# Sample latent attention: pages turned on VectorE in 32x32 blocks, scores over 32 rows in eight tiles

**Profiler page.** One profiled execution on the slowest core, in us unless ns is written; L12 is line 12 of the kernel. 1 busy time (PEld: TensorE's weight loads), 2 busy tenths in 40 slices (PEclk: granted clock), 3 DMA queues, 4 the chain that ended last, 5 costly groups with the idle time before them and its releaser, 6 DMA issues. The chain is left out here.

```text
span 1929.8 us, 46568 instructions
## 1 busy us (share of the span) xinstructions
PE 1852.8 (96%) x17736; PEld 1430.8 (74%) x17736; DVE 1071.8 (56%) x3017; ACT 890.7 (46%) x2042; POOL 419.4 (22%) x569
## 2 busy tenths in 40 slices
PE   7999999999999899999998799999999989999998
PEld 6988988767787666776776466666666668888886
DVE  5443443887744677777765455555556753333333
ACT  5332222888723555565555343444444543333432
POOL 0111101275021230232102222222222411121110
PEclk9999999999999999999999899999999989999999
DMA  8746554733476400121002797666784664444442
GB/s 296 178 101 136 124 106 110 236 112 124 123 201 186 147 23 18 48 78 29 27 18 97 211 256 249 212 221 225 224 248 154 214 185 144 136 126 125 141 136 68
DMA packets 293150, 279.46 MB, mean 145 GB/s; under 512 B 137528, under 2 KB 254600, under 8 KB 284040
## 3 DMA queue, kind: packets, MB, share of 16 engines
q1 hardware_dynamic: 274616, 184.51, 36.4%
q0 software_dynamic: 18352, 92.44, 13.5%
HBM read 212.99 MB, written 54.95 MB: 139 GB/s over the span
## 5 line engine op out<-in xcount | busy, mean ns | idle before, releaser
L104 PE MATMUL proj_acc<-proj_w_hi,proj_x_hi 128*128 128x512 f32 (+2 forms) x512 | 182.0, 356 | 11.7 <-DVE proj_x_lo L362 8.2
L105 PE MATMUL proj_acc<-proj_w_lo,proj_x_hi 128*128 128x512 f32 (+2 forms) x512 | 181.7, 355 | 0.0
L106 PE MATMUL proj_acc<-proj_w_hi,proj_x_lo 128*128 128x512 f32 (+2 forms) x512 | 181.4, 354 | 0.0
L1841 DVE CUSTOM_DVE_ANT_0 mla_probs<-mla_scores,keep_in_rms 128x512 f32<-128x512 f32 x192 | 124.8, 687 | 59.1 <-PE mla_scores L1715 58.8
L1791 ACT ACTIVATE mla_probs<-mla_probs,mla_bias 128x256 f32<-128x256 f32 (+15 forms) x128 | 152.9, 1196 | 8.2 <-DVE mla_bias L1845 7.0
L1715 PE MATMUL mla_scores<-prompt_kr_parts,mla_q_parts 64*128 64x512 f32 (+3 forms) x640 | 134.5, 366 | 0.0
L2201 PE MATMUL dec_scores<-dec_keysT,sample_q_lat 128*64 128x256 f32 x1024 | 125.0, 385 | 4.3 <-ACT dec_probs L2330 4.3
L2310 ACT ACTIVATE dec_keysT<-dec_turned 128x512 f32<-128x512 f32 (+1 forms) x160 | 89.4, 560 | 68.6 <-PE dec_turned L2157 61.0
L2316 ACT ACTIVATE dec_pT<-dec_outs 128x256 f32<-128x256 f32 x80 | 30.8, 385 | 192.1 <-PE dec_outs L2223 159.8
L104 PEld LDWEIGHTS proj_acc<-proj_w_hi,proj_x_hi 128*128 128x128 f32 x512 | 97.1, 190 | 23.1 <-issue 8.2
L2201 PEld LDWEIGHTS dec_scores<-dec_keysT,sample_q_lat 128*64 128x64 f32 x1024 | 75.2, 139 | 43.9 <-ACT dec_probs L2330 8.5
(11 more groups left out here) (448 smaller groups left out, 4665.4 us busy)
## 6 DMA issues: line engine op xcount, KB each, us to landing
featT<-proj_blocks SPq DMA_DIRECT2D x68, 180.0 KB, 4.9
win_v_tile<-wv_out SPq DMA_DIRECT2D x75, 128.0 KB
memory_x_raw<-in_xT SPq DMA_DIRECT2D x17, 512.0 KB, 5.5
proj_rows<-in_x SPq DMA_DIRECT2D x17, 512.0 KB, 4.0
late_ckv<-in_xT SPq DMA_DIRECT2D x17, 512.0 KB, 6.7
late_ckv<-in_x SPq DMA_DIRECT2D x17, 512.0 KB, 4.0
late_ckv<-late_ckv SPq DMA_DIRECT2D x264, 32.0 KB, 1.8
y_out<-host_buf POOLq DMA_DIRECT2D x16, 512.0 KB, 6.5
```

The costliest lines, as they stand in the source:

```text
L104: pe.matmul(out, lh, rh, start=start, stop=False)
L105: pe.matmul(out, lh, rl, start=False, stop=False)
L106: return pe.matmul(out, ll, rh, start=False, stop=stop)
L1841: dve.tensor_tensor_reduce(probs[:, u % 2, w, c * CH:c * CH + wide], scores[:, n % 3, 0:wide], add, -MLA_SCALE, -LOWEST, ALU.add, ALU.min, ...
```

**Timings so far.**

| what | value |
|---|---|
| time, median of 3 runs (lowest to highest) | 1924.63 us (1921.95 to 1934.67) |
| profiled execution: time, span | 1931.42 us, 1929.8 us |
| TensorE busy | 1852.8 us, 96% |
| TensorE weight loads busy | 1430.8 us, 74% |
| VectorE busy | 1071.8 us, 56% |
| ScalarE busy | 890.7 us, 46% |
| mean granted TensorE clock | 0.988 |
| transfers, mean | 145 GB/s |

**Computes.**

```python
def mla_sample(q_lat, q_rope, ckv_new, krope_new, ckv_past, krope_past):
    s_past = jnp.einsum('bthc,bkc->bhtk', q_lat, ckv_past) + jnp.einsum('bthr,bkr->bhtk', q_rope, krope_past)
    ...
    p, _ = masked_softmax_stats(jnp.concatenate([s_past, s_new], axis=-1) * MLA_SCALE, mask)
    return (jnp.einsum('bhtk,bkc->bthc', p[..., :P], ckv_past)
            + jnp.einsum('bhtk,bkc->bthc', p[..., P:], ckv_new))

def mixer_output(x, o_lat, o_b, o_c, gate, w_uv, w_out):
    ...
    return x + (o * jax.nn.silu(gate)) @ w_out
```

**Modification.** VectorE turns each group of a page in 32x32 blocks, as it did the rope keys, from the page to `keysT`, with no copy out of PSUM. The latent queries are stored to HBM once and loaded in four copies, one on each 32 partitions, so that the scores are sums over nine blocks of 32 columns (eight latent, one rope), each in eight tiles of 32 rows and 64 columns of TensorE. Two groups make one item with one maximum, one exponential, one turn of the probabilities in one copy by ScalarE, and one accumulation. The window and memory parts ride behind eight of the 32 pairs. Seven pages are kept ahead, not five. The window rows have one buffer, not two. In the output, the first tile's gated rows are turned by eight TensorE transposes into PSUM, not moved by transfers.

```diff
@@ class SampleState @@
-        self.q_rot = b.sb("q_rot", [P, 4, DEC_B, rows])
+        self.q_rot = b.sb("q_rot", [P, DEC_B, rows])
@@ def sample_attention @@
-    AHEAD = late.PAGES_AHEAD
+    NPAIR, PER_SAMPLE = NP // 2, NG // 2
+    AHEAD = 7
+    CB = KVL // UNIT
+    RIDES = {3: 0, 6: 1, 9: 2, 13: 3, 16: 4, 19: 5, 23: 6, 26: 7}
-    scores = b.ps("scores", [P, 2, 512])
-    turned = b.ps("turned", [P, 4, 512])
+    scores = b.ps("scores", [P, 4, 512])
+    p_turned = b.ps("p_turned", [P, 2, 512])
+    side = b.ps("side", [P, 512])
...
+        def load_queries(s):
+            if s >= 2:
+                sp.wait_ge(scores_done, NG * (s - 1))
+            src = io["q_lat"].rearrange("(k c) (s q) -> s c k q", c=UNIT, q=Q)[s]
+            for g in range(4):
+                sp.dma_start(q_quad[UNIT * g:UNIT * g + UNIT, s % 2, :, :], src).then_inc(q_loaded[s % 2], 16)
...
     def tensor(pe, output):
+        def score(n, i):
+            s, l = n // PER_SAMPLE, 2 * n + i
+            if i == 0:
+                if n:
+                    pe.wait_ge(exp_done, n)
+                if n % PER_SAMPLE == 0:
+                    pe.wait_ge(q_loaded[s % 2], 64 * (s // 2 + 1))
...
+            pe.wait_ge(k_turned, 3 * l + 3)
+            for k in range(CB + 1):
+                for h in range(2):
+                    for g in range(4):
+                        lanes = slice(UNIT * g, UNIT * g + UNIT)
+                        out = scores[h * Q:(h + 1) * Q, g, i * P:(i + 1) * P].rearrange("q (m t) -> q m t", t=UNIT)
+                        if k < CB:
+                            lhs = q_quad[lanes, s % 2, k, :]
+                            rhs = keysT[lanes, l % 2, h * HALF:(h + 1) * HALF, k * UNIT:(k + 1) * UNIT]
+                        else:
+                            lhs = q_rot[lanes, s, :]
+                            rhs = krT[lanes, l % 2, h * P:(h + 1) * P].rearrange("p (m t) -> p m t", t=UNIT)
+                        mm = pe.matmul(out, lhs, rhs, start=k == 0, stop=k == CB)
+            mm.then_inc(scores_done, 1)
...
+        for n in range(NPAIR):
+            s = rider_before(n)
+            score(n, 0)
+            if s is not None:
+                turn_rows_probs(n, s, 0)
+                score_rows(s, 1)
...
+            score(n, 1)
...
+            if s is not None:
+                turn_rows_probs(n, s, 1)
+                value_rows(n, s, 0)
+                value_rows(n, s, 1)
+            elif n:
                 value(n - 1)
...
+            turn_probs(n)
+            if n in RIDES:
+                turn_rows(RIDES[n], 0)
+                value(n)
+                turn_rows(RIDES[n], 1)
+                score_rows(RIDES[n], 0)
...
     def vector(dve, output):
+        def turn_keys(l, k):
+            if k == 0:
...
+                if l >= 2:
+                    dve.wait_ge(scores_done, l - 1)
+            if k < 2:
+                some = slice(k * HALF, (k + 1) * HALF)
+                dve.transpose(keysT[:, l % 2, some, :].rearrange("p m c -> p (m c)"), page_at(l)[:, some, :].rearrange("p m c -> p (m c)")).then_inc(k_turned, 1)
             else:
+                dve.transpose(krT[:, l % 2, :], kr[:, l % AHEAD, :] if l >= EARLY else host.pages_kr[l]).then_inc(k_turned, 1)
...
+            link(dve.tensor_reduce(gmax[:, u:u + 1], scores[:, :, 0:2 * P], AXY, ALU.max), max_done, n + 1)
...
+        for n in range(NPAIR):
+            s = rider_before(n)
+            ahead = n + 1 < NPAIR
+            if s is not None:
+                maxima_of_rows(s, 0)
+            if ahead:
+                turn_keys(2 * n + 2, 0)
+            if s is not None:
+                maxima_of_rows(s, 1)
+            if ahead:
+                turn_keys(2 * n + 2, 1)
...
             maxima(n)
...
+            if ahead:
+                turn_keys(2 * n + 2, 2)
+                turn_keys(2 * n + 3, 0)
+            if s is not None:
+                accumulate_rows(s, 0)
+            if ahead:
+                turn_keys(2 * n + 3, 1)
+                turn_keys(2 * n + 3, 2)
+            if s is not None:
+                accumulate_rows(s, 1)
+            elif n:
                 accumulate(n - 1)
...
@@ def output_projection @@
-        move_blocks(0)
...
+        def turn_first():
+            pe.wait_ge(gated_done, 2)
+            for j in range(DK):
+                mm = pe.transpose(y[:, j // 4, j % 4 * P:(j % 4 + 1) * P], blocks[:, j * P:(j + 1) * P], ident[:])
+            mm.then_inc(first_turned, 1)
```

More of the change, by code:

```diff
@@ L1923, in sample_attention @@
     WAYS = WIN_TILES * P // 2 + REST
[L1925 to L1945, removed]
+    MEM = slice(Q + W, Q + 2 * W)
     M = GK // P
@@ L1948, in sample_attention @@
     PG = GK // PAGE
+    CB = KVL // UNIT
+    LAST = DEC_B - 1
+    LEFT = LAST * PER_SAMPLE
+    RIDES = {3: 0, 6: 1, 9: 2, 13: 3, 16: 4, 19: 5, 23: 6, 26: 7}
+    MERGED = [[s for s in (2 * k, 2 * k + 1) if s < LAST] for k in range(4)]
     new = slice(SEQ, SEQ + NS)
@@ L1956, in sample_attention @@
     w_v = b.sb("w_v", [P, H_A * 2, VH])
[L1957 to L1966, removed]
+    shared = b.sb("shared", [P, DEC_B, Q])
+    latT = b.sb("latT", [P, 2, H_A, NS])
+    keysT = b.sb("keysT", [P, 2, M, KVL])
+    pT = b.sb("pT", [P, 2, M, Q])
+    more = b.sb("more", [P, 2, M, KVL])
+    gmax, gmax_win = b.sb("gmax", [P, 2]), b.sb("gmax_win", [P, 2])
+    shrink = b.sb("shrink", [P, NPAIR])
+    part = b.sb("part", [P, NPAIR])
     swap = b.sb("swap", [P, P])
@@ L1978, in sample_attention @@
     mem_inv = b.sb("mem_inv", [P, DEC_B])
[L1979 to L1987, removed]
+    k_rows = b.sb("k_rows", [P, WIN_TILES + REST_TILES, KVL])
@@ new lines, in keys_of, with turn_probs, value, turn_rows @@
+    def keys_of(k, c):
+        return (restT if k else winT)[:, c, :].rearrange("p (r m k) -> p m r k", r=2, k=Q)
+    def tensor(pe, output):
+        def score(n, i):
[5 more added lines that the diff above has]
+                    pe.wait_ge(q_loaded[s % 2], 64 * (s // 2 + 1))
+                if rider_before(n) is not None:
+                    pe.wait_ge(win_kept_act, 4 * rider_before(n) + 4)
+                    pe.wait_ge(win_kept_dve, 4 * rider_before(n) + 4)
+            pe.wait_ge(k_turned, 3 * l + 3)
[7 more added lines that the diff above has]
+                            rhs = keysT[lanes, l % 2, h * HALF:(h + 1) * HALF, k * UNIT:(k + 1) * UNIT]
+                        else:
+                            lhs = q_rot[lanes, s, :]
+                            rhs = krT[lanes, l % 2, h * P:(h + 1) * P].rearrange("p (m t) -> p m t", t=UNIT)
+                        mm = pe.matmul(out, lhs, rhs, start=k == 0, stop=k == CB)
+            mm.then_inc(scores_done, 1)
+        def turn_probs(n):
+            pe.wait_ge(exp_done, n + 1)
+            if n:
+                pe.wait_ge(pT_kept, n)
+            if rider_before(n) is not None:
+                pe.wait_ge(win_pT_kept, 2 * rider_before(n) + 2)
+            for j in range(M):
+                for h in range(2):
+                    mm = pe.transpose(by_block[:, h, j, :], probs[h * Q:(h + 1) * Q, j, :], ident[h * Q:(h + 1) * Q, h * Q:(h + 1) * Q])
+            mm.then_inc(p_done, 1)
+        def value(n):
+            pe.wait_ge(pT_kept, n + 1)
+            if n:
+                pe.wait_ge(acc_done, n)
+            if rider_before(n) is not None:
+                pe.wait_ge(win_acc, 2 * rider_before(n) + 2)
+            for i in range(2):
+                rows = page_at(2 * n + i)
+                for j in range(HALF):
+                    for h in range(2):
+                        mm = pe.matmul(outs[h * Q:(h + 1) * Q, 0:KVL], pT[:, h, i * HALF + j, :], rows[:, h * HALF + j, :],
+                                       start=i == 0 and j == 0, stop=i == 1 and j == HALF - 1)
+                mm.then_inc(pv_done, 1)
+        def turn_rows(s, k):
+            first, tiles = (WIN_TILES, REST_TILES) if k else (0, WIN_TILES)
+            if k:
+                pe.wait_ge(win_kept_act, 4 * s + 2)
+                pe.wait_ge(win_kept_dve, 4 * s + 2)
+            else:
+                pe.wait_ge(win_k_loaded, K_LOADS * (s + 1))
@@ L2153, in turn_keys @@
             for c in range(2):
-                for m in range(tiles_of(n)):
+                for m in range(tiles):
                     for r in range(2):
                         lanes = slice(r * Q, (r + 1) * Q)
-                        mm = pe.transpose(turned[:, 2 * c + r, m * Q:(m + 1) * Q], rows[lanes, first + m, c * P:(c + 1) * P], ident[lanes, lanes])
-                        if m == tiles_of(n) - 1:
-                            mm.then_inc(k_turned, 1)
-        def turned_within(n):
-            return n and ITEMS[n][0] == "past"
+                        mm = pe.transpose(scores[:, 2 * c + r, m * Q:(m + 1) * Q], k_rows[lanes, first + m, c * P:(c + 1) * P], ident[lanes, lanes])
+                        if m == tiles - 1:
+                            mm.then_inc(win_turned, 1)
```

(215 more changed lines are left out.)

442 lines of the change are left out of this document (202 added, 240 removed).

**Effect.** New time over old: 1.0493, so slower.

The changed kernel takes 2025.99 us (median of 9 runs, 2016.89 to 2032.99), the kernel before 1930.31 us beside it. The ratio is 1.0493, 95% interval 1.0469 to 1.0516: slower by about 95 us, where 1830 us was forecast.

What follows compares the result with a forecast made beforehand. TensorE was taken to set the pace of the 463 us sample attention, transfers next; 1925 - 103 + 10 - 7 gave about 1825 us, and the transfers' 343 us, with the stage near 360, made it 1830, range 1790 to 1890.

Steps and rivals of the forecast that it cites:

- The scores at 2.2 us a group, a gain of 103 us: Sample attention on TensorE: 144 score records a group take 2.2 us on eight tiles side by side, saving 1.6 us a group.
- The strongest way to slower: Sample attention scores: eight 32-row tiles at the rope's 42 ns a record, 6.0 us a group, about 2065 us; slower 0.11.
- The forecast stage of 360 us: Sample attention stage, 463 us long before the change, expected near 360 us after it.
- The transfers as the next limit, 343 us: Sample attention stage: transfers come next after TensorE, at a share of 0.74; 343 us is the least this traffic takes.
- VectorE's 8.1 us a pair of groups: VectorE's turning, maximum, accumulation and small operations: 8.1 us a pair, 258 us for 32 pairs, about 300 with window parts.
- The first output tile, 7 us: At the first output tile, 9.0 us of waiting mostly go; 7 us taken off the time.
- The order by itself: Sample attention: one score buffer, each pair on a maximum and exponential chain, window parts one after another; some 10 us added.

**Why the prediction was wrong.**

The main cause: TensorE runs out of instructions. The change replaces 64 records a group of 1024 rows (16 latent, 16 rope, 32 page transposes) by 144 small ones. The array can run them at 14 ns, as undisturbed runs in the trace show, but instructions arrive in packets of 16 KB, some 128 pairs of weight load and matmul, in this stage never less than 3.28 us apart and 4.59 us in the median. The 9216 score records take 291.7 us, 31.6 ns each, where what they replace took 240 us; about 67 us of it are stops at the edge of a packet, where the instructions of one end and those of the next begin, the largest single part of the 95 us that the kernel lost. With half the matmuls for the same columns, in otherwise equal kernels, the score stretch fell from 284.9 to 185.5 us and the time from 2170.3 to 2069.57 us; with all instructions and a quarter of the columns the score stretch stayed at 271.8 us. Shortage alone is not the whole loss: without those 67 us the kernel would still stand near 1960 us (an estimate), behind the 1930 us of the kernel before.

- **The scores at 2.2 us a group, a gain of 103 us.** This is the step that failed. The sum went by columns: 18 records on each of eight tiles, 0.95 ns a column. It measured 291.7 / 64 = 4.6 us. The columns were priced right, but the sum put at nothing what it takes to bring an instruction, when eight tiles need one every 14 ns. Error: about 150 of the 196 us between forecast and result, of which some 67 us are stops at the edge of a packet and some 47 us other stops of over 0.3 us.
- **The strongest way to slower** was named as eight tiles no faster per record than the rope's 42 ns, for 2065 us. Its direction and size came near (31.6 ns, 2026 us), but by luck, since its mechanism was not what happened: the array isn't slow, it stands still. The forecast, which gave a slower kernel a chance of 0.11, didn't ask how many instructions a microsecond the kernel before took: 12800, weight loads included, over its 463 us stage, 28 a microsecond. The forecast stage of 360 us needs 23000, 64 a microsecond; 256 in 4.59 us are 56, and 78 at the shortest distance. The changed stage got 42.
- **The transfers as the next limit, 343 us.** They did not bind as a sum of bytes: VectorE's turning shows no wait for a page transfer in the changed kernel. They act in another way: with three quarters of the page transfers left out, the score records went from 31.6 to 26.6 ns and the time from 2026 to 1964.13 us. The stops at the edges of packets stayed (49.6 and 54.7 us over the 48 groups that lost their transfers), while other stops of over 0.3 us fell from 31.2 to 1.8 us.
- **VectorE's 8.1 us a pair of groups.** The parts were near (1.22 us a transpose, 1.22 us the maximum), and it isn't the limit: it waited 124 us for scores before it could turn the next keys.
- **The clock.** The forecast kept it. The stage's granted clock was 0.90, not 0.99, with half speed for 114 us instead of 12; 29 of the 114 us lie at the stage's opening, where TensorE had first waited 6.9 us for the copies of the queries. The value matmuls on the pages went from 119 to 137 us. It is a smaller part of the scores: at the half clock a record took 35.3 ns, at the full clock 30.5.
- **The first output tile, 7 us.** The wait in front of it fell from 9.0 to 1.7 us as forecast, but 3.7 us of wait stand in front of another tile, and the time behind the attention is the same, 395 for 394 us.
- **The order by itself** (one buffer of scores, each pair behind a chain of maximum and exponential, for which 10 us were added) isn't ruled out as a smaller part. What is neither scores, page transposes nor page values grew from 105 to 125 us, and with four of nine score blocks left out the kernel takes 1928.72 us, no less than the kernel before. What the full change would take with instructions in time and seven page slots was not run, since the second pair of key buffers takes the place of two page slots. That stays open, as does why a packet takes 3.3 us to follow another, and how a page transfer stops TensorE.

**What to carry to other kernels.**

Before splitting matmuls into smaller tiles, count the instructions, weight loads included, that the stage will need in a microsecond, and compare with what the instruction queue has been seen to deliver (here 256 in 3.3 us at best, in 4.6 us in the median of the stage). Idle time of TensorE that ends with "issue" in the middle of one line points to this limit where the stops end shortly after a packet of the instruction queue and lie whole packets apart, here some 127 matmuls; "issue" without that can be something else. Fewer, longer matmuls helped here, shorter ones didn't. And compare an experiment with a control that shares its side effects: to halve the score matmuls, the kernel was rebuilt with four key buffers and five page slots, which cost 144 us by itself (2170.3 us for 2026), more than the 101 us that the halving gave back.

**What the runs showed of the hardware that had not been expected.**

- Instruction packets of 16 KB follow each other at 3.28 us at the least, and the least is 3.28 to 3.52 us in all six kernels with scores in tiles of 32 rows; 3.28 us over 128 is 26 ns for each pair of a weight load and a matmul.
- Where TensorE outruns them, it stands at the same places of the program: 19 of the 23 long stops by "issue" recur, within one record, in the kernel with three quarters of the page transfers left out.
- Page transfers did not make these stops longer. They came with others of over 0.3 us, away from the edges of packets, which were all but gone in the groups without transfers (31.2 to 1.8 us).
- Records of 32 rows, 64 columns of the array and 128 streamed columns run at 14 ns each in eight tiles while instructions last, 128 of them in 1.8 us.
- With three quarters of the columns left out and no instruction saved, the time rose from 2026 to 2048 us in a single execution; the granted clock of the stage fell from 0.90 to 0.75, and the value matmuls took 37 us more.
